# Paired products in a new order, pooling and filler at other places, and a variance kept instead of summed again

**Profiler page.** One profiled execution on the slowest core, in us unless ns is written; L12 is line 12 of the kernel. 1 busy time (PEld: TensorE's weight loads), 2 busy tenths in 40 slices (PEclk: granted clock), 3 DMA queues, 4 the chain that ended last, 5 costly groups with the idle time before them and its releaser, 6 DMA issues.

```text
span 2427.9 us, 28041 instructions
## 1 busy us (share of the span) xinstructions
PE 2272.4 (94%) x10192; PEld 1763.4 (73%) x10192; DVE 1257.0 (52%) x1956; ACT 895.2 (37%) x1475; POOL 369.3 (15%) x231
## 2 busy tenths in 40 slices
PE   7879799999999999899999988999989887999998
PEld 5646588888776766688888776558768665888886
DVE  4466554244374444553343564258479678444344
ACT  3444443233244444342242443322443243332333
POOL 0000420000330001500002510124023264000001
PEclk9999999999999999999999999879999998999999
DMA  6012123333233322233333223113212132323322
GB/s 164 15 37 63 57 85 97 104 95 96 78 88 81 103 79 61 64 101 113 87 95 104 86 80 93 35 44 108 83 54 57 48 91 61 102 80 108 91 76 72
DMA packets 360224, 196.43 MB, mean 81 GB/s; under 512 B 12575, under 2 KB 355372, under 8 KB 360124
## 3 DMA queue, kind: packets, MB, share of 16 engines
q1 hardware_dynamic: 360124, 195.10, 28.1%
HBM read 192.93 MB, written 2.14 MB: 80 GB/s over the span
## 4 chain that ended last, share of the span: by engine, by line
PE 79%; DVE 12%; ACT 4%; issue 3%; SPq 1%; DMA 0%; POOL 0%; DVEq 0%; ACTq 0%; POOLq 0%
PE PB L394 21%; PE PB L396 21%; PE PB L395 21%; PE PB L495 2%; PE PB L1314 2%; PE PB L476 2%; PE PB L1316 2%; PE PB L1315 2%; PE PB L522 1%; DVE WL L364 1%; PE PB L1342 1%; DVE ATT L2737 1%; ACT WH L358 1%; DVE XX L2728 1%; DVE PR L600 1%
## 5 line engine op out<-in xcount | busy, mean ns | idle before, releaser
L394 PE MATMUL PB<-XH,WH 128*128 128x512 f32 (+1 forms) x1344 | 538.5, 401 | 44.4 <-DVE XL L788 23.3
L395 PE MATMUL PB<-XL,WH 128*128 128x512 f32 (+1 forms) x1344 | 531.6, 396 | 0.0
L396 PE MATMUL PB<-XH,WL 128*128 128x512 f32 (+1 forms) x1344 | 530.9, 395 | 0.0
L358 ACT ACTIVATE WH<-RAW 128x1024 fp32r<-128x1024 f32 (+2 forms) x367 | 369.6, 1010 | 397.4 <-PE PB L396 368.0
L374 DVE TENSOR_TENSOR WL<-RAW,WH 128x1024 fp32r<-128x1024 f32 x192 | 252.6, 1316 | 186.7 <-ACT WH L358 177.0
L394 PEld LDWEIGHTS PB<-XH,WH 128*128 128x128 f32 (+1 forms) x1344 | 257.1, 191 | 106.0 <-issue 48.3
L396 PEld LDWEIGHTS PB<-XH,WL 128*128 128x128 f32 (+1 forms) x1344 | 256.6, 191 | 56.4 <-issue 0.8
L395 PEld LDWEIGHTS PB<-XL,WH 128*128 128x128 f32 (+1 forms) x1344 | 256.8, 191 | 53.3 <-issue 0.8
L364 DVE TENSOR_TENSOR WL<-RAW,WH 128x1024 fp32r<-128x1024 f32 (+3 forms) x135 | 168.6, 1251 | 153.9 <-ACT WH L358 153.6
L396 PE MATMUL PB<-HH,WL 128*128 128x512 f32 x512 | 199.2, 389 | 0.0
L394 PE MATMUL PB<-HH,WH 128*128 128x512 f32 x512 | 199.2, 389 | 0.0
(11 more groups left out here) (504 smaller groups left out, 3534.3 us busy)
## 6 DMA issues: line engine op xcount, KB each, us to landing
RAW<-in_w_up SPq DMA_DIRECT2D x64, 512.0 KB, 4.1
RAW<-in_w_down SPq DMA_DIRECT2D x64, 512.0 KB, 3.8
RAW<-in_w_ffn_gate_up SPq DMA_DIRECT2D x44, 512.0 KB, 3.7
RAW<-in_w_gate SPq DMA_DIRECT2D x32, 512.0 KB, 3.9
RAW<-in_od_w_in SPq DMA_DIRECT2D x24, 512.0 KB, 6.4
RAW<-in_w_in SPq DMA_DIRECT2D x24, 512.0 KB, 3.9
RAW<-in_ple_w_gate SPq DMA_DIRECT2D x16, 512.0 KB, 3.9
RAW<-in_w_ffn_down SPq DMA_DIRECT2D x16, 512.0 KB, 3.8
```

Source lines behind the costliest of these rows:

```text
L358: act.activation(WH[:, s, 0:nb], RAW[:, s, 0:nb], ACT.Copy).then_inc(hi_done[s], 1)
L394: pe.matmul(PB[b][0:m, 0:n], WH[:, s, k, 0:m], rh[:, kk, :], start=kk == 0, stop=False)
L395: pe.matmul(PB[b][0:m, 0:n], WH[:, s, k, 0:m], rl[:, kk, :], start=False, stop=False)
L396: x = pe.matmul(PB[b][0:m, 0:n], WL[:, s, k, 0:m], rh[:, kk, :], start=False, stop=kk == last)
```

**Old kernel.**

- median of 3 runs: 2430.73 us (2430.47 to 2431.83)
- the profiled execution's own time: 2429.74 us
- its span: 2427.9 us
- TensorE (PE) busy: 2272.4 us, 94%
- VectorE (DVE) busy: 1257.0 us, 52%
- ScalarE (ACT) busy: 895.2 us, 37%
- GpSimd (POOL) busy: 369.3 us, 15%
- TensorE in the chain that ended last: 79%
- mean granted TensorE clock: 0.963 of full speed

**Reference program.**

```python
def second_block(x, mem, ...):
    u = rms_norm(h, norm_mix_pre)
    z = u @ w_in
    (hq, hf, hi, hg, pz, sq, sk, sv, iq, ik, iw, mq) = split(z)
    y_a = hgrn2_mixer(hq, hf, hi, hg, ...)      # recurrent branch
    y_b = pool_mixer(pz, pool_w, pool_scale)    # means of 2, 4, 8, 16 tokens
    y_c = dsa_mixer(sq, sk, sv, iq, ik, iw)     # indexer scores, top 128 keys, attention
    mk, mv = split(rms_norm(mem, norm_mem) @ w_mem_kv)
    y_m = mem_attention(mq, mk, mv)
    merged = sum(sigmoid(u @ w_gate[b]) * (y[b] @ w_branch[b]) for b in range(4))
    h = h + rms_norm(merged @ w_out, norm_mix_post)
    u = rms_norm(h, norm_ffn_pre)
    gt, up = split(u @ w_ffn_gate_up)
    return h + rms_norm((silu(gt) * up) @ w_ffn_down, norm_ffn_post)
```

**Change tried.** The paired product takes both tiles' products with the high part of a piece as soon as that part is there, and the product with its low part one piece later. It is used in one more place, the output product of the third block. The sum of the squares of x, which GpSimd computed a second time, is replaced by the mean square plus epsilon of the norm before, written to DRAM and read back on all partitions. In the third block the transpose of the memory values comes behind the first pair, the pooling means move between the steps of the memory attention, the sparse attention gets filler behind its first scores, gates move by one step, and the last gates and copies of the recurrent branch stand in another order.

```diff
-            def lin_pair(rh, rl, before):
-                pair = [lin_parts(pe, st, [8], rh, rl, before=before), lin_parts(pe, st, [8], rh, rl, k0=1, mo=1)]
-                for _ in itertools.zip_longest(*pair):
-                    pass
+            def lin_pair(rh, rl, names, key):
...
+                for k in range(DT + 1):
+                    if k < DT:
+                        wait(pe, names[0], (key, k))
+                        for e in range(2):
+                            s = slots[e][0]
+                            pe.matmul(PB[ms[e] % 2][:], WH[:, s, k], rh[:, k], start=k == 0, stop=False)
+                            pe.matmul(PB[ms[e] % 2][:], WL[:, s, k], rh[:, k], start=False, stop=False)
+                    if k:
+                        wait(pe, names[1], (key, k - 1))
+                        for e in range(2):
+                            s = slots[e][0]
+                            x = pe.matmul(PB[ms[e] % 2][:], WH[:, s, k - 1], rl[:, k - 1], start=False, stop=k == DT)
...
@@ TensorE: beginning of the third block, sparse attention, last gates, output
+                lin_pair(XH, XL, ("r_hi", "r_lo"), "mixpre")
                 turn("mv", MVT, 4)
-                lin_pair(XH, XL, lambda k: wait(pe, "r_lo", ("mixpre", k)))
...
+                def dsa_start():
+                    for _ in range(8):
+                        next(tiles)
                 def dsa_between(c):
-                    for _ in range(12):
+                    for _ in range(11):
                         next(tiles)
-                pe_attend(pe, ("dsa",), 2, dsa_between)
+                pe_attend(pe, ("dsa",), 2, dsa_between, dsa_start)
...
-                fill = itertools.chain(gated(2), *(gate_parts(0, o) for o in range(6)))
+                fill = itertools.chain(gated(2), *(gate_parts(0, o) for o in range(5)))
...
                 branch_out(0, 1)
+                last_gate(5)
                 branch_out(0, 2)
...
-                lin_loop([8], 8, MGH, MGL, first=lambda k: wait(pe, "r_lo", ("merged", k)))
-                pe.wait_ge(sem["cross"], cnt.value("cross", ("xs", DT - 1)))
-                pe.matmul(PB[3][:], ONES[:], SUMXX[:], start=True, stop=True)
+                lin_loop([8], 8, MGH, MGL, pair=(("r_hi", "r_lo"), "merged"))
@@ the queue of the weight loads
-                for c in first[:3]:
+                for c in first[:5]:
                     loadn(W[:, :, c:c + P], 8, P)
                 sp.wait_ge(sem["rn"], cnt.value("rn", ("mixpre", DT - 1)))
...
+                sp.dma_start(var_dram, TMP[0:1, :]).then_inc(sem["var_out"], 16)
...
+                sp.dma_start(VARX[:], var_dram.to_broadcast([P, T])).then_inc(sem["var_in"], 16)
@@ GpSimd
-            pool.wait_ge(sem["y_lo"], cnt.value("y_lo", ("hg", 1)))
-            for j in range(DT):
-                done(pool.tensor_tensor(SQT[:] if j else SUMXX[:], X[:, j], X[:, j], ALU.mult), "cross", ("xx", j))
...
-                    done(pool.tensor_tensor(SUMXX[:], SUMXX[:], SQT[:], ALU.add), "cross", ("xs", j))
@@ ScalarE
-                copy_out(IQ[:, 0])
-                act_attend(act, ("mem",), 2, mem_between)
+                act_attend(act, ("mem",), 2, mem_between, lambda: copy_out(IQ[:, 0]))
...
-                    if r in (9, 18):
-                        gate_act(3, r // 9 - 1)
+                    if r in (8, 17):
+                        gate_act(3, r // 8 - 1)
...
-                act_attend(act, ("dsa",), 2, dsa_between)
+                act_attend(act, ("dsa",), 2, dsa_between, lambda: copy_out(ACC[:, 0]))
...
+                gate_act(2, 0)
                 level_exp(0)
-                gate_act(2, 0)
...
-                last_act(2)
-                high_of(6)
                 for pr in range(2):
                     act.wait_ge(sem["hg_o"], cnt.value("hg_o", pr))
...
+                last_act(2)
                 act.preload_act_table_set(LN_TABLE)
@@ VectorE
+                def pool_means(j):
+                    if j == 0:
...
                 def mem_between(c):
...
+                    if c < 2:
+                        pool_means(c)
...
-                    if lv in (1, 2):
-                        hgrn_prepare(11 + lv)
...
-                done(dve.tensor_tensor(CROSS[:], PB[3][:], CROSS[:], ALU.add), "ln_v", "ffnpre")
+                dve.wait_ge(sem["var_in"], 16)
+                done(dve.scalar_tensor_tensor(CROSS[:], CROSS[:], 1.0 / D, VARX[:], ALU.mult, ALU.add), "ln_v", "ffnpre")
```

More of the change, by code:

```diff
@@ L94 @@
  topk hsp hg_x hg_prod hg_read hg_e hg_d hg_o hg_small hx mn m2 varb ln_v x_full sum7q pj pj_free memsum cross xsum
- asum ysum yt yo ot_in xt_in z r_tok merge os brf""".split()
+ asum ysum yt yo ot_in xt_in z r_tok merge os brf var_out var_in""".split()
 def program(nc, known, t):
@@ L268, in program @@
         CROSS = at("CROSS", [P, T], F32, mixer + 18432)
-        SUMXX = at("SUMXX", [P, T], F32, arena + 8192)
-        SQT = at("SQT", [P, T], F32, arena + 10240)
+        VARX = at("VARX", [P, T], F32, arena + 8192)
         YSQ = at("YSQ", [P, 2, T], F32, arena + 12288)
@@ L293, in program @@
         band_dram = nc.dram_tensor("band_scratch", (8, 384), F32).ap()
+        var_dram = nc.dram_tensor("var_scratch", (1, T), F32).ap()
         decay_dram = nc.dram_tensor("decay_scratch", (16, T), F32).ap()
@@ L629, in dve_out, with act_attend @@
             done(dve.tensor_tensor(ol[:, tile], PB[6][:], oh[:, tile].bitcast(F32), ALU.subtract), "o_lo", gp)
-        def act_attend(act, kinds, n_pairs, between=nothing):
+        def act_attend(act, kinds, n_pairs, between=nothing, start=None):
             steps = steps_of(kinds, n_pairs)
@@ L634, in act_attend @@
                 act_exp(act, *steps[0], e)
+            if start:
+                start()
             for c, (kind, g, qb) in enumerate(steps):
@@ L643, in act_attend, with dve_attend @@
             act_out(act, *steps[-1][:2])
-        def dve_attend(dve, kinds, n_pairs, between=nothing):
+        def dve_attend(dve, kinds, n_pairs, between=nothing, last=True, start=None):
             steps = steps_of(kinds, n_pairs)
             dve_max(dve, *steps[0])
+            if start:
+                start()
             for c, (kind, g, qb) in enumerate(steps):
@@ L654, in dve_attend @@
                 between(c)
-            dve_out(dve, *steps[-1][:2])
+            if last:
+                dve_out(dve, *steps[-1][:2])
         def pe_misc(pe, k, fn):
@@ L833, in program @@
         HALF_TILES |= {N_GATE[br] + 3 * i + 1 for br in (3, 1, 2) for i in range(4)}
-        G_LAST = {o: N_GATE[0] + n for o, n in enumerate((0, 1, 2, 3, 4, 5, 8, 10))}
-        B_LAST = {o: N_GATE[0] + n for o, n in enumerate((6, 6, 7, 7, 9, 9, 11, 11))}
+        G_LAST = {o: N_GATE[0] + n for o, n in enumerate((0, 1, 2, 3, 4, 6, 8, 10))}
+        B_LAST = {o: N_GATE[0] + n for o, n in enumerate((5, 5, 7, 7, 9, 9, 11, 11))}
         HALF_TILES |= set(B_LAST.values())
@@ L931, in gate_loads @@
                     if br == 0:
-                        for o in range(6):
+                        for o in range(4):
                             gate_load(o)
[L934 to L939, removed]
+                        for i in range(4):
+                            gate_load(4 + i)
+                            branch_load(i)
                         return
@@ L948, in second_loads @@
                 sp.dma_start(CNT[:], t["tab_b"][:, C_CNT:C_CNT + 2 * T].rearrange("p (a n) -> p a n", a=2)).then_inc(sem["pw_in"], 16)
+                sp.dma_start(var_dram, TMP[0:1, :]).then_inc(sem["var_out"], 16)
                 for j in range(2):
                     sp.dma_start(PW[:, j], t["pool_w_2"][0, 2 * j:2 * j + 2].rearrange("e c d -> (e c) d")).then_inc(sem["pw_in"], 16)
-                for c in first[3:]:
+                for c in first[5:]:
                     loadn(W[:, :, c:c + P], 8, P)
@@ L961, in second_loads @@
                 gate_loads(0)
+                sp.wait_ge(sem["y_lo"], cnt.value("y_lo", ("hg", 1)))
+                sp.wait_ge(sem["var_out"], 16)
+                sp.dma_start(VARX[:], var_dram.to_broadcast([P, T])).then_inc(sem["var_in"], 16)
                 load_loop(wview("w_out_2"), [8], 8)
@@ L1113, in _ @@
             done(pool.memset(PZ[:, :, 0:16], 0.0), "zeroed", "pz")
+            pool.wait_ge(sem["var_out"], 16)
             done(pool.memset(TMP[:], 1.0), "zeroed", "tmp")
@@ L1224, in mem_squares @@
                 done(go(), "varb", "mem")
-            def lin_pair(rh, rl, before):
-                pair = [lin_parts(pe, st, [8], rh, rl, before=before), lin_parts(pe, st, [8], rh, rl, k0=1, mo=1)]
-                for _ in itertools.zip_longest(*pair):
-                    pass
+            def lin_pair(rh, rl, names, key):
+                ms = [st.m, st.m + 1]
+                slots = [st.slot(e) for e in range(2)]
+                for e in range(2):
+                    if ms[e] >= 2:
+                        evac_of(pe, ms[e] - 2)
```

(85 more changed lines are left out.)

3 lines of the change are left out of this document (removed).

**Estimate beforehand.** The prediction took TensorE, busy for 94% of the span, to bound the kernel. Its terms summed to 28.5 us, so 2402 us, between 2370 and 2420, leaving out another 25 us for the index stage's clock.

**After the run.** Run time went down by 2.3%.

The changed kernel takes 2375.55 us (median of 4 runs, 2373.81 to 2377.7) against 2431.07 us before (4 runs): a ratio of 0.9772, 95% interval 0.9755 to 0.9789, so 55.5 us less. The profiled execution took 2373.81 us, with a span of 2372.0 us against 2427.9 us.

A forecast was written before the change was run, and what follows sets the result against it.

The forecast's parts named there:

- the likeliest case: Whole kernel: the terms sum to 28.5 us, giving 2402 us, with the index stage's clock gain left out.
- this term: Index stage, 58 us at granted clock 0.57: a shorter wait keeps full clock, another 25 us, chance 0.45, outside the sum.
- The case with it: Whole kernel with the index stage kept at full clock: another 25 us, so 2377 us; chance 0.45.
- pairs at the four layer norms: Four layer norms, 23.3 us of waiting for XL: paired products starting on high parts save one DVE step each, 4 us.
- beginning of the third block: Product goes ahead of the transpose that waits 6.0 of 6.7 us at L1164: 5 us.
- memory attention without the pooling at its start: Memory attention's start: pooling means leave it; their part of the 8.5 us at L476 is 5.2: 4 us.
- sparse attention's start filled: Sparse attention's start: eight pieces of filler for its 3.3 us wait, and the half clock behind goes too: 5 us.
- gates, and the levels: L1314's waits, 3.4 and 3.8 us, halved by earlier gates: 3.5 us; nothing for levels, DVE busy 90.96 of 95 us.
- output product: Merged sum, 6.3 us wait: two tiles share the late pieces and GpSimd's square sums are gone: 5 us.
- last norm: Before the last feed-forward, where the wait is 13.0 us: paired products starting on the high parts save 2 us.
- The GpSimd sums: Merged sum: GpSimd's square sums gone, named with the shared late pieces for 5 us together.
- The way to a slower time: Memory attention: pooling delays normalising, a new idle time drops the clock; 70 us at half speed, near 2440 us.

**Why the time fell twice as far as predicted.**

The prediction was 2402 us, a fall of 28.5 us; the kernel fell by 55.5 us, to 2375.55 us. The direction was right and the time lies inside the stated range of 2370 to 2420 us, but the likeliest case was the wrong one.

**The main cause.** In the stage of the index scores, ScalarE's first gate (weight copy, table load and tanh, 2.9 us in a row) was taken one score earlier. TensorE's wait behind it fell from 3.43 to 1.01 us, and its clock then stayed at 1.00 where it had run at half speed for 54.6 us. That stage went from 68.90 to 43.25 us. With the two gates put back and the rest of the change kept, the kernel took 2399.05 us; with the two gates moved and nothing else changed, 2407.73 us against 2430.71 us. So the gates are worth 23.0 to 23.5 us, nearly half of the whole: 25.7 us in their stage, less 2.6 us in the choice of keys behind it, where TensorE now waits 3.4 us for VectorE.

**The step that failed.** The prediction saw this term and its size: 58 us at a granted clock of 0.57, worth 25 us more if the shorter wait kept the clock up. It gave that a chance of 0.45 and left it out of the sum, and the term came whole. The case with it stood at 2377 us, and that this is so near the measured time is in part luck, as the other terms gave more than forecast and the choice of keys took 2.6 us back. That the wait would halve, to about 1.7 us, was mis-sized; it measured 1.01 us. The ground for the chance was that the levels of the recurrent branch, with waits of up to 2.0 us, stay at a clock of 0.98. The waits of up to 2.0 us did leave the clock up there, but the reading passed over a longer one in the same 95 us of the kernel before, ahead of a gate product:

```profile
PE PB L1314 <- ACT RS L1942: 3.8, 1, 3.8
```

Behind that one the clock did fall, for 3.4 us (0.50 from 1812.4 to 1815.8 us), and came back among weight products in a row. So a mean of 0.98 over the levels hid a fall that ended early, while a wait no longer than that was followed by 54.6 us at half clock in the index stage.

The row that would have raised the chance was in the trace before: in the 15 us ahead of the index stage's wait the same kinds of products in alternation, scores and gate products, had run at 1.00. Here is that stretch of the kernel before, and the 49.5 us behind the wait:

```profile
1541.00:1556.00 15.00, 15.00 (x50) 7.58 (x48) 4.77 (x10) 3.90 (x10) 0.00 (x0) 1.00 0.00 0
```

```profile
1560.00:1609.50 49.50, 48.32 (x74) 19.10 (x72) 10.76 (x17) 8.57 (x16) 3.64 (x3) 0.50 0.09 27
```

The wait lies between the two, but it is not the only difference: the scores grow from 256 columns ahead of it to 512 behind it. That the wider scores alone don't hold the clock down is shown by the changed kernel, which ran all of them at 1.00. That the length of the wait is the cause was tried directly: with the gate at its new place and three more tanh ahead of it, which made the wait 2.9 us, the clock fell again and the kernel took 2387.04 us.

**The other terms.** Without the two gates of the index stage the change was worth 31.7 us (2399.05 against 2430.71 us), and the measured column below adds up to as much. The sum had 28.5 us, of which some 1.7 us stood for the wait in the index stage. One by one the terms differ. Each is read from one trace of either kernel, and only the pairs and GpSimd's sums were run by themselves:

| term, as predicted | predicted, us | measured, us | why |
|---|---|---|---|
| pairs at the four layer norms | 4 | 5.8 | waits 23.3 to 17.8 us; with the pairs alone changed 5.8 too |
| beginning of the third block | 5 | 1.7 | the wait of 6.0 us moved to the pair, 6.2 us, for the same copy |
| memory attention without the pooling at its start | 4 | 2.6 | a wait of 5.2 us went, one of 2.7 us for the normalising came |
| sparse attention's start filled | 5 | 7.2 | as argued; the wait and the half clock behind it went |
| gates, and the levels | 3.5 with the index stage's wait, and nothing for the levels | 6.2 in the levels | see below |
| output product | 5 | 8.2 | 2.0 with the pair alone; 1.2 at most by GpSimd's sums; the rest goes with the order of last gates and norm, not run alone |
| last norm | 2 | 0 | 1.7 us earlier, given back behind it, where 3.4 us more ran at half clock |

The wait at the third block's beginning did not depend on what TensorE did first. It was not for x: in the changed kernel the products ahead ended at 1429.4 us, and the high part of the first piece of the normalised x was ready at 1428.9 us. TensorE waited for VectorE's copy of the memory values out of the two PSUM banks, which the pair needs for its own results (start, duration, line, what, idle before):

```profile
1428.26 0.63 ACT L1924 ACTIVATE XH<-ACC 128x512 fp32r<-128x512 f32 x1 [3.19 <-DVE ACC L2521]
1434.87 0.42 DVE L2507 TENSOR_TENSOR MVT<-PB,MRB 128x256 f32<-128x256 f32 x1
1435.65 0.77 PE L1239 MATMUL PB<-XH,WH 128*128 128x512 f32 x1 [6.22 <-DVE MVT L2507]
```

In the kernel before, the transpose waited for the same copy: it ended at 1442.6 us, and the transpose began at 1442.7. The step that failed here is that the product could go ahead of that wait.

The levels were put at nothing on a poor ground. The prediction read that VectorE was busy for 90.96 of 95 us there and added nothing, though two prepared pieces of its work leave them. Where one engine fills a stretch, less work for it may well shorten the stretch: VectorE's busy time between the sparse attention and the last level fell from 102.22 to 96.39 us, by 5.8 us, and the stretch by 6.2 us. TensorE's waits there changed too: the gate's 3.8 us and 4.8 us for VectorE's inputs of the levels' products went, and 4.5 us for the low half of a branch's input, also VectorE's work, came. How much of the 6.2 us is the two pieces and how much the gate was not tried alone.

The GpSimd sums were named as a part of the output product's gain. With them put back that stretch took 1.2 us more, 88.90 against 87.73 us, and the kernel 2375.63 us, no more than without them. So they are 1.2 us of the 8.2 at most.

**The way to a slower time** that the prediction named, a new wait in the memory attention and a fall of the clock behind it, did begin. With the pooling inside it that attention has the wait of 2.7 us, and the clock fell behind it for 3.4 us. It came back among the weight products that stand between that attention's steps.

The Trainium skill, in "TensorE: Matmul & The Clock Gate", Part 1, lists two states of the clock gate, 1.2 GHz and 2.4 GHz. The traces agree: windows cut behind a fall show 0.50 and the next ones 1.00. The same part puts a busy engine at the upper level; here the measurement differs and decides, since TensorE was busy for 48.32 of 49.50 us, as far as its busy time is modelled, and stayed at 0.50.

**What stays open.** Once fallen in the stage of the index scores, the clock came back at the second branch product after 27.3 us with the lengthened wait and after 30.7 us with the paired products alone, where it fell again 3.4 us later. It did not come back before the stage's end in the kernel before (54.6 us), with both gates back (54.6 us) and with the first gate alone back (51.2 us). A second wait of 1.2 us was suspected of keeping it down; without that wait it stayed down all the same. What decides it isn't known, nor which property of the mix of scores and gate products holds it low.

**What to carry to other kernels.**

Price a wait of TensorE by the granted clock of what follows it: 3.4 us of waiting were followed by 3.4 us at half clock where dense weight products came next, and by 54.6 us where score products of 64 rows were mixed in. When a stage sits at half clock throughout, look at the one wait where it fell, and at the stretch ahead of it; if the same mix ran at full clock there, shortening that wait may give the whole stage back, as it did here. And an idle row names the wait but not its slack: ask when the data for whatever is put in its place will be there, and when the bank that it writes will be free.

**What the runs showed of the hardware.**

The clock came back much sooner among dense weight products than in the mix of scores and gate products. In the changed kernel the choice of keys begins with a wait of 3.41 us, as long as the old one of the index stage, and dense products behind it. Two windows behind that wait, half clock and full:

```profile
1585.70:1589.00 3.30, 3.30 (x10) 2.53 (x9) 3.23 (x10) 2.00 (x2) 0.87 (x1) 0.50 0.00 0
1589.10:1600.00 10.90, 10.90 (x49) 9.03 (x49) 10.80 (x28) 1.12 (x2) 5.27 (x3) 1.00 0.43 123
```

It is back after 3.4 us. In the index stage, with products of 64 rows between the full ones, the same wait was followed by 51.2 to 54.6 us at half clock in three kernels, and by 30.7 us in a fourth.

VectorE's subtraction of two 128x512 tiles took 0.68 to 0.69 us in the changed kernel while GpSimd was idle, and 1.78 us the one time that it ran beside GpSimd's subtractions on weights (mean of the eight 821 ns). With GpSimd adding and multiplying beside it the mean was 1634 ns. TensorE's wait for the low part of a weight, also VectorE's work, grew from 1.6 to 2.8 us with it, and the kernel's time was the same within its spread.
